# Two weight chunks in one DMA of 1 MB from the second r block on

## The chip, the cores and the metric

The kernel runs on the 8 cores of one Trainium2 chip, as one program with different data on each core. The metric is the device time of the slowest core in microseconds; less is better. Weights come from HBM through 16 DMA engines for each core.

## The reference

One layer of a hybrid decoder, in float32, for a prompt of 512 tokens and 8 sequences of 4 new tokens (D_MODEL 2048, D_FF 5632). What matters here are the products with weights, in this order:

```python
proj = xn @ w_in                       # split into q, k, v, r, a_lr, cb, cc, ch, cu, cv
o_gla = rmsnorm_per_head(gla(q, k, v, loga)) * gla_g * silu(r)
o_conv = cb * conv3(cc * ch)
o_cm = gelu(cu) * (Wm @ layernorm(gelu(cv)) + bias)
h = x + concat([o_gla, o_conv, o_cm]) @ w_out
x = h + (silu(hn @ w_gate) * (hn @ w_up)) @ w_down     # hn = rmsnorm(h)
y = rmsnorm(x) * final_g
```

The outputs are y for prompt and new tokens, the states of the gated linear attention and of the convolution, and the rows of the chunk mixer.

## The kernel before, in words

Each core computes all columns for its own 64 prompt tokens and 4 new tokens, so each core reads all weights, 206 MB on its SyncE queue. The weights are cut into **chunks** of 256 rows by 512 columns (128 partitions x 1024 float32, 512 KB). `BLOCKS` is the order of the blocks of columns: k, cv, q, cc, ch, cb, cu, v0, v1, r0, r1, out0 to out3, then gate0, up0 to gate10, up10, then down0 to down3. A block has 8 chunks (down: 22), 384 in all. The chunks that matter here are r0 from 72, **r1 from 80, out0 from 88**, out1 96, out2 104, out3 112, **gate0 from 120**, up0 128, gate1 136.

Each chunk takes the same way through the engines: SyncE issues its DMA into a raw slot; ScalarE casts it to `w_hi` (line 1099), VectorE forms the rest `w_lo` (line 1554) and counts `lo_ready`; TensorE then makes three products for each of its two halves (lines 446 to 448) and counts `chunk_used`. `w_hi` and `w_lo` are rings of 4. A raw slot is free again once VectorE has read it, so SyncE waits on `lo_ready`. The counter starts with the 8 steps of the x tiles: `lo_ready` n means that chunk n - 9 is split.

There are 30 raw slots, places in SBUF that fall free as the mixing phase ends: 0 to 4 in `raw`, 5 to 12 `raw_room`, 13 and 14 in `early`, 15 and 16 `raw_partner`, 17 to 24 `raw_late`, 25 to 27 in `early`, 28 `raw_gates`, 29 `raw_mixing`. `raw_slots()` (line 84) works out, before the kernel is built, which slot each chunk takes and what SyncE waits for. Before gate0 a chunk takes the slot that fell free first. **From gate0 on** (`PAIRED`) two chunks go in one DMA of 1 MB into two slots that lie side by side (`PAIRS`); slots 4, 27, 28 and 29 have no neighbour and are given up there. After chunk 143 (`SHARED_LAST`) eight more slots are given up, and nine pairs remain, 18 chunks.

SyncE has one queue, in the order of the chunks (line 341), and waits in it: a chunk whose slot is not free holds back all that follow, also those whose slots are free. Nothing else reorders the DMAs. The other engines' order is written by hand and does not depend on the slots.

Of the kernel before, what the change touches and what calls it, by code (L numbers as in the profile page):

```python
# [24 lines left out]
P = 128  # L25
# [8 lines left out]
TX = TP + TO - C  # L34
# [26 lines left out]
FIRST, NCH = {}, 0  # L61
# [5 lines left out]
def last_chunk(block):  # L67
# [11 lines left out]
PAIRS = ((0, 1), (2, 3), *[(ROOM_SLOT[i], ROOM_SLOT[i + 1]) for i in range(0, ROOM, 2)],  # L79
         *[(i, i + 1) for i in range(RAW + ROOM, SINGLE_E, 2)])  # L80
PAIRED = FIRST["gate0"]


def raw_slots():

    comes = [("ms", f"ax{2 * j + 1}", AX_FIRST + 2 * j + 1) for j in range(ROOM)]
    comes += [("ms", f"e{HEADS - 1}", FIRST["cc"] - 1), ("ms", f"e{HEADS - 1}", FIRST["cc"] - 1)]
    comes += [("used", last_chunk("cv") + 1, last_chunk("cv") + 1 + j) for j in range(LAST)]
    late = 4 * [FIRST["v1"]] + [FIRST["v1"] + 6] + 3 * [FIRST["r0"]]
    comes += [("used", c, c) for c in late]
# [4 lines left out]
    for r in range(XCH + NCH):  # L100
        if r - XCH >= PAIRED:
            if r % 2 == 0:
                ready = {slot: (i, after) for i, (slot, after) in enumerate(free)}
                pairs = [p for p in PAIRS if p[0] in ready and p[1] in ready and (r - XCH < SHARED_LAST or p[0] not in SHARED)]
                pair = min(pairs, key=lambda p: max(ready[q][0] for q in p))
                afters = [ready[q][1] for q in pair]
                free = [f for f in free if f[0] not in pair]
                uses[pair[0]] += 1
            slots.append((pair[r % 2], uses[pair[0]], afters if r % 2 == 0 else None))
            if r % 2:  # L110
                free += [(q, ("lo", r + 1)) for q in pair]
            continue
# [33 lines left out]
def build(nc, t):  # L146
    with ExitStack() as ctx:
# [133 lines left out]
        slots = raw_slots()  # L281

        def raw_slot(r):

            slot, use, _ = slots[r]
            if r - XCH >= PAIRED and slot < RAW:
                at = slot // 2 * 2 * CK * TX + slot % 2 * CK * W
                return raw[:].rearrange("p i f -> p (i f)")[:, at:at + CK * W], raw_in[slot // 2 * 2], 16 * use
            places = [raw[:, i, :] for i in range(RAW)] + [room[:, (i + 3) % ROOM, :] for i in range(ROOM)]
            places += [E[:, E_M + i * CK * W:E_M + (i + 1) * CK * W] for i in range(MORE)]  # L290
            places += [partner_room[:, i, :] for i in range(LAST)]
            places += [late[:, i, :] for i in range(ROOM)]
            places += [E[:, E_KT + i * CK * W:E_KT + (i + 1) * CK * W] for i in range(2)]
            places += [E[:, E_U:E_U + CK * W], gates_room[:], mixing_room[:]]
            holder = [a for a, b in PAIRS if slot in (a, b)][0] if r - XCH >= PAIRED else slot
            return places[slot], raw_in[holder], 16 * use

        def raw_pair(r):

            slot = slots[r][0]  # L300
            if slot < RAW:
                return raw[:].rearrange("p i f -> p (i f)")[:, slot * CK * TX:slot * CK * TX + 2 * CK * W]
            if slot < RAW + ROOM:
                at = ROOM_SLOT.index(slot)
                return room[:, at:at + 2, :].rearrange("p i f -> p (i f)")
# [6 lines left out]
            return late[:, slot - LATE:slot - LATE + 2, :].rearrange("p i f -> p (i f)")  # L312

        def acc(name):

# [23 lines left out]
        @block.sync  # L339
        def _(sp):  # L340
            for r in range(XCH + NCH):

                for kind, n in [after for after in slots[r][2] or () if after]:
# [7 lines left out]
                if r - XCH >= PAIRED:  # L351
                    if r % 2 == 0:
                        c = r - XCH
                        src = t["w_gu"][(c - FIRST["gate0"]) // 2] if c < FIRST["down0"] else t["w_down"][(c - FIRST["down0"]) // 2]
                        sp.dma_start(raw_pair(r), src).then_inc(come, 16)
                    continue

                if r < 2 * XCH and r % 2 == 0:
                    sp.dma_start(slot, t["x_t"][r // 2]).then_inc(come, 16)
                    continue  # L360
                c = r // 2 if r < 2 * XCH else r - XCH
                if c < FIRST["out0"]:
# [1311 lines left out]
```

## Time and profile before

| | |
|---|---|
| median of 3 runs | 708.79 us (707.85 to 725.47) |
| the profiled execution | 706.14 us |
| its span, slowest core (core 3) | 704.0 us |
| spans of the 8 cores | 699.3 to 704.0 us |
| mean granted TensorE clock | 0.994 to 0.998 |
| TensorE busy | 664.6 us, 94% of the span |
| DMA over the span | 214.27 MB, mean 304 GB/s |

The profile is of core 3. A time in it counts from the first instruction of the span; the profiled execution's own time is 2.1 us more than its span. Busy time of TensorE is modelled for overlapping matmuls, so its share is not a measure of what it could still do. The DMA share is the mean over 16 DMA engines.

### The profile page before, as it was taken

Reading aid. Unit: us, or ns where it says so; the run is one execution under the profiler, and the core shown is the slowest. Engines: PE = TensorE matmul, PEld = TensorE weight load, DVE = VectorE, ACT = ScalarE, POOL = GpSimd, SP = SyncE. Lnnn points to the kernel's source line nnn. Section 1 sums busy time; section 2 is a strip of 40 time slices with the busy share of each in tenths; the row PEclk is TensorE's granted clock in tenths of the full one; section 3 lists DMA queues with packets and bytes.
Section 4 is the critical chain, followed back from the end, with each engine's and each line's share of the span. In section 5 each row is a group of like instructions: output and inputs, shape, how many; then the busy total and the mean of one; then the engine's idle time right before and its main releaser. Section 6 shows DMA issues by size and latency. Waiting matters only on the chain.

```text
span 704.0 us, 8995 instructions; the slowest of 8 cores (699.3 to 704.0 us)
## 1 busy us (share of the span) xinstructions
PE 664.6 (94%) x3293; PEld 430.4 (61%) x3293; DVE 559.2 (79%) x614; ACT 501.8 (71%) x614; POOL 33.1 (5%) x43
## 2 busy tenths in 40 slices
PE   3999999999999999999999999999998999999995
PEld 3997656788787455656656666655454545455552
DVE  4633887987798699989989999887777877778884
ACT  4558677877757878897778777766666666666664
POOL 0131800000100000000000000000000000000000
PEclk9999999999999999999999999999999999999999
DMA  8998399898899998999999999999999999999971
GB/s 242 313 304 240 94 273 301 272 315 267 247 329 335 332 323 286 331 340 337 325 342 341 338 337 336 337 337 335 332 340 337 336 339 336 340 335 337 331 266 35
DMA packets 39684, 214.27 MB, mean 304 GB/s; under 512 B 4927, under 2 KB 4948, under 8 KB 22286
## 3 DMA queue, kind: packets, MB, share of 16 engines
q1 hardware_dynamic: 37600, 206.11, 88.6%
q0 software_dynamic: 1888, 7.53, 3.7%
q8 instruction: 26, 0.43, 0.3%
q14 instruction: 18, 0.15, 0.1%
q10 hardware_dynamic: 152, 0.06, 0.1%
HBM read 212.52 MB, written 1.16 MB: 304 GB/s over the span
## 4 chain that ended last, share of the span: by engine, by line
PE 44%; DMA 32%; DVE 13%; ACT 7%; issue 3%; DVEq 0%; ACTq 0%; SPq 0%
DMA raw<-w_down_in 17%; DMA raw<-w_gu_in 14%; PE bank L446 14%; PE bank L447 14%; PE bank L448 14%; DVE w_lo L1554 8%; ACT w_hi L1099 4%; DMA vec<-vecs_in 1%; ACT L731 1%; ACT squares L731 1%; DVE early L1235 1%; DVE log_terms L1240 0%; ACT log_terms L731 0%; PE bank L536 0%; PE bank L534 0%
## 5 line engine op out<-in xcount | busy, mean ns | idle before, releaser
L1554 DVE TENSOR_TENSOR w_lo<-raw,w_hi 128x1024 fp32r<-128x1024 f32 x108 | 131.2, 1234 | 44.7 <-ACT w_hi L1099 42.1
L446 PE MATMUL bank<-w_hi,hn 128*68 128x512 f32 x352 | 140.2, 398 | 7.0 <-DVE w_lo L1554 6.3
L1099 ACT CAST w_hi<-raw 128x1024 fp32r<-128x1024 f32 x108 | 111.2, 1048 | 48.5 <-PE bank L448 15.8
L447 PE MATMUL bank<-w_hi,hn 128*68 128x512 f32 x352 | 138.4, 393 | 0.0
L448 PE MATMUL bank<-w_lo,hn 128*68 128x512 f32 x352 | 138.2, 393 | 0.0
L1554 DVE TENSOR_TENSOR w_lo<-raw_room,w_hi 128x1024 fp32r<-128x1024 f32 x83 | 99.4, 1221 | 21.4 <-ACT w_hi L1099 19.2
L1099 ACT CAST w_hi<-raw_room 128x1024 fp32r<-128x1024 f32 x83 | 85.4, 1049 | 33.9 <-PE bank L448 14.0
L1554 DVE TENSOR_TENSOR w_lo<-early,w_hi 128x1024 fp32r<-128x1024 f32 x74 | 88.5, 1222 | 16.9 <-ACT w_hi L1099 14.4
L1554 DVE TENSOR_TENSOR w_lo<-raw_late,w_hi 128x1024 fp32r<-128x1024 f32 x71 | 84.8, 1222 | 15.4 <-ACT w_hi L1099 12.8
L1099 ACT CAST w_hi<-early 128x1024 fp32r<-128x1024 f32 x74 | 75.7, 1048 | 29.1 <-PE bank L448 12.2
L1099 ACT CAST w_hi<-raw_late 128x1024 fp32r<-128x1024 f32 x71 | 72.8, 1049 | 27.6 <-DMA raw_late<-w_gu_in 9.2
L446 PEld LDWEIGHTS bank<-w_hi,hn 128*68 128x68 f32 x352 | 48.6, 138 | 50.3 <-DVE w_lo L1554 18.6
L446 PE MATMUL bank<-w_hi,hid_h 128*68 128x512 f32 x176 | 70.5, 400 | 6.5 <-DVE w_lo L1554 5.9
L447 PE MATMUL bank<-w_hi,hid_l 128*68 128x512 f32 x176 | 69.2, 393 | 0.0
L448 PE MATMUL bank<-w_lo,hid_h 128*68 128x512 f32 x176 | 69.1, 393 | 0.0
L448 PEld LDWEIGHTS bank<-w_lo,hn 128*68 128x68 f32 x352 | 48.5, 138 | 32.5
L447 PEld LDWEIGHTS bank<-w_hi,hn 128*68 128x68 f32 x352 | 48.6, 138 | 28.3
L1554 DVE TENSOR_TENSOR w_lo<-raw_partner,w_hi 128x1024 fp32r<-128x1024 f32 x40 | 48.0, 1222 | 13.2 <-ACT w_hi L1099 12.2
L446 PE MATMUL bank<-w_hi,own 128*70 128x512 f32 x128 | 51.3, 401 | 2.8 <-DVE w_lo L1554 2.7
L1099 ACT CAST w_hi<-raw_partner 128x1024 fp32r<-128x1024 f32 x40 | 41.0, 1049 | 15.2 <-PE bank L448 5.4
L448 PE MATMUL bank<-w_lo,own 128*70 128x512 f32 x128 | 50.6, 395 | 0.0
L447 PE MATMUL bank<-w_hi,own 128*70 128x512 f32 x128 | 50.5, 395 | 0.0
(249 smaller groups left out, 1001.7 us busy)
## 6 DMA issues: line engine op xcount, KB each, us to landing
raw<-w_in_in SPq DMA_DIRECT2D x47, 512.0 KB, 8.3
raw_late<-w_gu_in SPq DMA_DIRECT2D x21, 1024.0 KB, 17.1
raw_room<-w_gu_in SPq DMA_DIRECT2D x20, 1024.0 KB, 17.4
early<-w_gu_in SPq DMA_DIRECT2D x19, 1024.0 KB, 18.6
raw<-w_gu_in SPq DMA_DIRECT2D x19, 1024.0 KB, 19.1
raw_room<-w_down_in SPq DMA_DIRECT2D x10, 1024.0 KB, 24.5
early<-w_down_in SPq DMA_DIRECT2D x10, 1024.0 KB, 24.4
raw_late<-w_down_in SPq DMA_DIRECT2D x10, 1024.0 KB, 24.8
```

The lines of the kernel that those rows point to most:

```text
L446: pe.matmul(out, op_h, mv_h, start=first, stop=False)
L447: pe.matmul(out, op_l, mv_h, start=False, stop=False)
L448: return pe.matmul(out, op_h, mv_l, start=False, stop=last)
L731: return nc.scalar.activation(out, x, func, **kw)
L1099: nc.scalar.copy(w_hi[:, c % RING, :, :].rearrange("p k f -> p (k f)"), w[:, 0:CK * W])\
L1235: chain(v.scalar_tensor_tensor(out=loga[rows, i, :], in0=bank[rows, :], scalar=scale, in1=b_a[rows, :], op0=ALU.mult, op1=ALU.add))
L1554: v.tensor_tensor(w_lo[:, c % RING, :, :].rearrange("p k f -> p (k f)"), w[:, 0:CK * W], f32(w_hi[:, c % RING, :, :].rearrange("p k f -> p ...
```

## The change

Pairs begin at r1 (chunk 80) and not at gate0 (chunk 120). Between the two, `groups()` also offers the four slots without a neighbour (`LONE`) for one chunk each; from gate0 on pairs alone, as before. A pair may only begin at an even chunk, so a chunk with an odd number that follows a lone slot must take a lone slot too. Among the groups that fit, the one whose later slot fell free first is taken. The weights of r1 and of the out blocks are laid out in HBM so that two chunks lie together (8 KB for each partition in place of 4 KB), r1 as a tensor of its own, `w_r`. The number of SyncE's weight DMAs goes down by 17.

```diff
+UNIT = 2
+PAIRED, TAPER = FIRST["r1"], 0
+PAIRS = [(0, 1), (2, 3), *[(ROOM_SLOT[i], ROOM_SLOT[i + 1]) for i in range(0, ROOM, 2)],
+         *[(i, i + 1) for i in range(RAW + ROOM, SINGLE_E, 2)]]
+LONE = [(i,) for i in (RAW - 1, SINGLE_E, SINGLE_A, SINGLE_C)]
+
+
+def groups(c):
+
+    if c < PAIRED or c >= NCH - TAPER:
+        return [(i,) for i in range(SLOTS)]
+    return PAIRS + (LONE if c < FIRST["gate0"] else [])
...
-        slot, after = free.pop(0)
-        uses[slot] += 1
-        slots.append((slot, uses[slot], [after]))
-        free.append((slot, ("lo", r + 1)))
-        for j, (kind, what, chunk) in enumerate(comes):
-            if r - XCH == chunk + 2:
-                free.append((RAW + j, (kind, what)))
+    while len(slots) < XCH + NCH:
+        r = len(slots)
+        c = r - XCH
+        ready = {slot: i for i, (slot, _) in enumerate(free)}
+        fit = [g for g in groups(c) if all(q in ready for q in g) and len(g) <= 2 - r % 2]
+        fit = [g for g in fit if c + len(g) - 1 <= SHARED_LAST or not set(g) & set(SHARED)]
+        group = min(fit, key=lambda g: (max(ready[q] for q in g), -len(g)))
+        afters = [free[ready[q]][1] for q in group]
...
+                elif slots[r][3] is not None:
+                    c = r // 2 if r < 2 * XCH else r - XCH
+                    sp.dma_start(raw_group(r), weights(c, slots[r][4])).then_inc(come, 16)
...
-            "w_in": chunks(win), "w_out": chunks(wo), "w_gu": wgu, "w_down": wdown,
+            "w_in": chunks(win)[:FIRST["r1"]], "w_r": together(chunks(win)[FIRST["r1"]:], UNIT), "w_out": together(chunks(wo), UNIT), "w_gu": wgu, "w_down": wdown,
```

What `raw_slots()` gives before and after at the places that matter (chunk: slots, what SyncE waits for; a bare number is a count of `lo_ready`, "used" one of `chunk_used`):

| chunks | before | after |
|---|---|---|
| 79 | 14: 67 | 14: 67 |
| 80, 81 | 8: 68; 2: 69 | 8+9: 68 and 71 |
| 82, 83 | 16: 70; 9: 71 | 2+3: 69 and 72 |
| 84, 85 | 3: 72; 4: 73 | 4: 73; 29: the mixer's product zc |
| 86, 87 | 10: 74; 29: zc | 17+18: used 64 |
| 88, 89 | 5: 75; 17: used 64 | 19+20: used 64 |
| 90, 91 | 18, 19: used 64 | 10+11: 74 and 77 |
| 92, 93 | 20: used 64; 0: 76 | 28: 78; 27: 83 |
| 94, 95 | 11: 77; 28: 78 | 12+5: 80 and 75 |
| 96, 97 | 6: 79; 12: 80 | 25+26: 81 and 82 |
| 98 to 101 | 81; used 70; 82; 83 | 21+22, 23+24: used 70, 72 |
| 120, 121 | 19+20: 100 and 101 | 10+11: 99 and 100 |
| 122, 123 | 25+26: 107 and 109 | 12+5: 103 and 104 |
| 124, 125 | 21+22: 108 and 111 | 25+26: 105 and 106 |
| 126, 127 | 23+24: 112 and 113 | 21+22: 107 and 108 |
| 144, 145 | 25+26: 132 | 25+26: 133 and 134 |
| 162, 163 | 25+26: 154 | 25+26: 153 and 154 |

SyncE's queue at the change from r1 to out0, before (a row is a DMA or several alike, the name of the weights behind the arrow):

```order
L366 DMA raw_mixing<-w_in_in 128x1024 [waits ms_done]
L366 DMA raw_room<-w_out_in 128x1024 [waits lo_ready]
L366 DMA raw_late<-w_out_in 128x1024 [waits chunk_used] x4
L366 DMA raw<-w_out_in 128x1024 [waits lo_ready]
L366 DMA raw_room<-w_out_in 128x1024 [waits lo_ready]
L366 DMA raw_gates<-w_out_in 128x1024 [waits lo_ready]
```

And after, from chunk 85 to chunk 97:

```order
L371 DMA raw_mixing<-w_r_in 128x1024 [waits ms_done]
L371 DMA raw_late<-w_r_in 128x2048 [waits chunk_used]
L371 DMA raw_late<-w_out_in 128x2048 [waits chunk_used]
L371 DMA raw_room<-w_out_in 128x2048 [waits lo_ready]
L371 DMA raw_gates<-w_out_in 128x1024 [waits lo_ready]
L371 DMA early<-w_out_in 128x1024 [waits lo_ready]
L371 DMA raw_room<-w_out_in 128x2048 [waits lo_ready]
L371 DMA early<-w_out_in 128x2048 [waits lo_ready]
```

The slots of `raw_late` are taken by two chunks at once, and the lone slots 28 (`raw_gates`, chunk 92) and 27 (`early`, chunk 93) stand ahead of the next pairs.

SyncE's queue at the change from out3 to gate0, before:

```order
L366 DMA raw_mixing<-w_out_in 128x1024 [waits lo_ready]
L366 DMA raw_room<-w_out_in 128x1024 [waits lo_ready]
L366 DMA raw_late<-w_out_in 128x1024 [waits lo_ready]
L355 DMA raw_late<-w_gu_in 128x2048 [waits lo_ready]
L355 DMA early<-w_gu_in 128x2048 [waits lo_ready]
```

And after:

```order
L371 DMA raw_mixing<-w_out_in 128x1024 [waits lo_ready]
L371 DMA raw_late<-w_out_in 128x2048 [waits lo_ready] x2
L371 DMA raw_room<-w_gu_in 128x2048 [waits lo_ready] x2
L371 DMA early<-w_gu_in 128x2048 [waits lo_ready]
L371 DMA raw_late<-w_gu_in 128x2048 [waits lo_ready] x2
```

The first pairs of gate0 go to `raw_room` where they went to `raw_late` and `early`. From chunk 162 on both orders take the same slots for the pair at 162 and wait for the same last count at each pair.

## Rows read from the trace of the kernel before

**Rows 1.** The page: the span, and busy time of each engine.
```profile
span 704.0 us, 8995 instructions; the slowest of 8 cores (699.3 to 704.0 us)
PE 664.6 (94%) x3293; PEld 430.4 (61%) x3293; DVE 559.2 (79%) x614; ACT 501.8 (71%) x614; POOL 33.1 (5%) x43
```

**Rows 2.** Chain of waits from 425 us on: start us, us, what.
```profile
430.75 22.60 DMA raw<-w_gu_in
...
656.95 24.22 DMA raw<-w_down_in
```

**Rows 3.** ScalarE's longest wait, 190 to 430 us, then 430 to 690: total, times, longest.
```profile
ACT w_hi L1099 <- PE bank L448: 42.1, 109, 1.5
...
ACT w_hi L1099 <- DMA raw<-w_down_in: 11.5, 9, 1.8
```

**Rows 4.** Stages: length, busy PE, PEld, DVE, ACT, POOL, clock, DMA share, GB/s.
```profile
205.00:255.00 50.00, 47.85 (x267) 31.68 (x267) 39.92 (x53) 37.34 (x51) 0.57 (x1) 1.00 1.00 332
...
270.00:275.00 5.00, 5.00 (x26) 3.13 (x25) 4.85 (x9) 4.47 (x9) 0.00 (x1) 1.00 0.72 232
275.00:280.00 5.00, 5.00 (x24) 2.98 (x22) 4.85 (x6) 4.01 (x5) 1.02 (x2) 1.00 0.95 258
280.00:285.00 5.00, 5.00 (x26) 3.08 (x25) 5.00 (x7) 4.64 (x11) 0.00 (x0) 1.00 1.01 312
285.00:345.00 60.00, 59.63 (x267) 35.63 (x266) 54.56 (x59) 50.75 (x61) 0.00 (x0) 1.00 1.00 337
...
430.00:680.00 250.00, 237.34 (x995) 130.41 (x993) 198.62 (x178) 166.79 (x177) 0.00 (x0) 1.00 1.00 336
```

**Rows 5.** SyncE's issues of chunks 79, 80 and 83: start us, us, DMA.
```profile
193.82 0.33 SPq L366 DMA_DIRECT2D early<-w_in_in  x1
196.40 0.33 SPq L366 DMA_DIRECT2D raw_room<-w_in_in  x1
...
201.69 0.33 SPq L366 DMA_DIRECT2D raw_room<-w_in_in  x1
```

**Rows 6.** SyncE's issues of chunks 92, 95 (lo_ready 78) and 101 (lo_ready 83).
```profile
212.66 0.99 SPq L366 DMA_DIRECT2D raw_late<-w_out_in  x1
...
216.82 0.33 SPq L366 DMA_DIRECT2D raw_gates<-w_out_in  x1
...
224.56 0.33 SPq L366 DMA_DIRECT2D early<-w_out_in  x1
```

**Rows 7.** SyncE's first three issues of gate0, chunks 120, 122 and 124.
```profile
257.65 0.33 SPq L355 DMA_DIRECT2D raw_late<-w_gu_in  x1
270.25 0.33 SPq L355 DMA_DIRECT2D early<-w_gu_in  x1
272.52 0.33 SPq L355 DMA_DIRECT2D raw_late<-w_gu_in  x1
```

**Rows 8.** Issue to landing, us (last), of DMAs at 257.65, 270.25, 193.82, 212.66, 179.68.
```profile
raw_late<-w_gu_in SPq DMA_DIRECT2D x1, 1024.0 KB, 14.9
early<-w_gu_in SPq DMA_DIRECT2D x1, 1024.0 KB, 7.0
early<-w_in_in SPq DMA_DIRECT2D x1, 512.0 KB, 10.4
raw_late<-w_out_in SPq DMA_DIRECT2D x1, 512.0 KB, 12.5
raw_room<-w_in_in SPq DMA_DIRECT2D x1, 512.0 KB, 4.6
```

**Rows 9.** Chunk 162: its issue, and its time from issue to landing.
```profile
333.10 0.33 SPq L355 DMA_DIRECT2D early<-w_gu_in  x1
...
early<-w_gu_in SPq DMA_DIRECT2D x1, 1024.0 KB, 9.6
```

**Rows 10.** ScalarE's casts of chunk 80, and of chunks 91 and 92.
```profile
233.96 1.05 ACT L1099 CAST w_hi<-raw_room 128x1024 fp32r<-128x1024 f32 x1 [1.01 <-PE bank L448]
...
254.06 2.00 ACT L1099 CAST w_hi<-raw_late 128x1024 fp32r<-128x1024 f32 x2 [0.17 <-ACT early L731]
```

More of the change, by code:

```diff
@@ L99, in raw_slots @@
     uses, slots = [0] * (RAW + len(comes)), []
[L100 to L112, printed above, removed]
-        slot, after = free.pop(0)
-        uses[slot] += 1
-        slots.append((slot, uses[slot], [after]))
-        free.append((slot, ("lo", r + 1)))
-        for j, (kind, what, chunk) in enumerate(comes):
-            if r - XCH == chunk + 2:
-                free.append((RAW + j, (kind, what)))
+    while len(slots) < XCH + NCH:
[6 more added lines that the diff above has]
+        afters = [free[ready[q]][1] for q in group]
+        free = [f for f in free if f[0] not in group]
+        uses[group[0]] += 1
+        for i, slot in enumerate(group):
+            slots.append((slot, group[0], uses[group[0]], afters if i == 0 else None, len(group)))
+            free.append((slot, ("lo", r + i + 1)))
+            for j, (kind, what, chunk) in enumerate(comes):
+                if c + i == chunk + 2:
+                    free.append((RAW + j, (kind, what)))
     return slots
@@ L283, in raw_slot @@
         def raw_slot(r):
-            slot, use, _ = slots[r]
-            if r - XCH >= PAIRED and slot < RAW:
+            slot, holder, use, _, _ = slots[r]
+            if slot < 4 and r - XCH >= PAIRED:
                 at = slot // 2 * 2 * CK * TX + slot % 2 * CK * W
-                return raw[:].rearrange("p i f -> p (i f)")[:, at:at + CK * W], raw_in[slot // 2 * 2], 16 * use
-            places = [raw[:, i, :] for i in range(RAW)] + [room[:, (i + 3) % ROOM, :] for i in range(ROOM)]
-            places += [E[:, E_M + i * CK * W:E_M + (i + 1) * CK * W] for i in range(MORE)]
@@ L291, in raw_slot @@
[L291 to L300, printed above, removed]
+                place = raw[:].rearrange("p i f -> p (i f)")[:, at:at + CK * W]
+            else:
+                places = [raw[:, i, :] for i in range(RAW)] + [room[:, (i + 3) % ROOM, :] for i in range(ROOM)]
+                places += [E[:, E_M + i * CK * W:E_M + (i + 1) * CK * W] for i in range(MORE)]
+                places += [partner_room[:, i, :] for i in range(LAST)]
+                places += [late[:, i, :] for i in range(ROOM)]
+                places += [E[:, E_KT + i * CK * W:E_KT + (i + 1) * CK * W] for i in range(2)]
+                places += [E[:, E_U:E_U + CK * W], gates_room[:], mixing_room[:]]
+                place = places[slot]
@@ L301, in raw_pair, with raw_group @@
+            return place, raw_in[holder], 16 * use
+        def raw_group(r):
+            slot, _, _, _, n = slots[r]
+            if n == 1:
+                return raw_slot(r)[0][:, 0:CK * W]
             if slot < RAW:
-                return raw[:].rearrange("p i f -> p (i f)")[:, slot * CK * TX:slot * CK * TX + 2 * CK * W]
+                return raw[:].rearrange("p i f -> p (i f)")[:, slot * CK * TX:slot * CK * TX + n * CK * W]
             if slot < RAW + ROOM:
                 at = ROOM_SLOT.index(slot)
-                return room[:, at:at + 2, :].rearrange("p i f -> p (i f)")
+                return room[:, at:at + n, :].rearrange("p i f -> p (i f)")
@@ L311, in raw_pair, with weights @@
                 return partner_room[:].rearrange("p i f -> p (i f)")
-            return late[:, slot - LATE:slot - LATE + 2, :].rearrange("p i f -> p (i f)")
+            return late[:, slot - LATE:slot - LATE + n, :].rearrange("p i f -> p (i f)")
+        def weights(c, n):
+            for name, first, unit in (("w_down", FIRST["down0"], 2), ("w_gu", FIRST["gate0"], 2), ("w_out", FIRST["out0"], UNIT),
+                                      ("w_r", FIRST["r1"], UNIT), ("w_in", 0, 1)):
+                if c >= first:
+                    at = (c - first) % unit * CK * W
+                    return t[name][(c - first) // unit][:, at:at + n * CK * W]
         def acc(name):
@@ L341, in _ @@
             for r in range(XCH + NCH):
-                for kind, n in [after for after in slots[r][2] or () if after]:
+                for kind, n in [after for after in slots[r][3] or () if after]:
                     if kind == "lo":
@@ L1598, with together @@
     wgu = np.stack([a["w_gate"][0].reshape(D, GU, W), a["w_up"][0].reshape(D, GU, W)], axis=2).reshape(D, 2 * DFF)
[L1599 to L1601 removed]
+    def together(x, unit):
+        return np.ascontiguousarray(x.reshape(-1, unit, P, CK * W).transpose(0, 2, 1, 3).reshape(-1, P, unit * CK * W))
+    wgu, wdown = together(chunks(wgu), 2), together(chunks(a["w_down"][0]), 2)
     ws, bs = a["cm_ws"][0], a["cm_bs"][0]
```

19 lines of the change are left out of this document (removed).

## The prediction

> **What bounds the kernel now.** Start with the page: TensorE shows as busy for 664.6 of the 704.0 us [rows 1], but matmul ends are modelled, so that number says little about the bound. Read the chain of waits next, from 425 us on: it consists of long pieces of DMA, the first from 430.75 us, the last of 24.22 us from 656.95 us, with a cast and a subtraction or two between them [rows 2]. Then ask what the casts of ScalarE (w_hi) wait for, before and after that point. From 190 to 430 us they wait for TensorE, 42.1 us in 109 waits, and the answer has no row in which a cast waits for a DMA; from 430 us on the costliest releasers are weight DMAs, the first of them 11.5 us [rows 3]. So the kernel has two parts: up to about 430 us the compute engines set the pace and weights lie ready, after it the weight stream does.
>
> The table by stages says what that is worth. From 205 us on the 16 DMA engines are busy all the time, at 332 GB/s with DMAs of 512 KB, and at 336 to 337 GB/s with DMAs of 1 MB [rows 4]. The bytes are fixed, so the end of the weight stream, and with it the end of the kernel, lies where the stream's rate and its own idle time put it. **Time that the DMA engines lose at 200 or 270 us is therefore lost at the end as well**, although no cast waits for it then: the weights of chunk 80 are issued at 196.40 us and cast at 233.96, and chunk 92, which landed at 212.66 + 12.5 = 225.2 us, is cast in the row that begins at 254.06 [rows 5, 6, 8, 10]. A stall of SyncE costs nothing to the casts (nearly 30 us of cover) and everything to the stream, as soon as the queue behind it is empty.
>
> There is one such place now. At 257.65 us SyncE issues the first pair of gate0, and the next only at 270.25, as its slots wait for chunk 100 [rows 7]. The first pair lands 14.9 us after its issue, at 272.55, so the second came 2.3 us before the queue's end [rows 7, 8]; that was too late for full rate: 232, 258 and 312 GB/s in three stretches of 5 us, where 337 is usual [rows 4].
>
> **The change part by part.** (1) The old gap goes. The new order needs lo_ready 99 and 100 for chunk 120, 103 and 104 for chunk 122, 105 and 106 for 124: steps of two to four chunks, where the old one went from 101 to 109. The queue holds some 15 us of work there [rows 8], so nothing runs dry. Gain: (337 - 232 + 337 - 258 + 337 - 312) x 5 / 337 = **-3.1 us** [rows 4].
>
> (2) Larger DMAs from chunk 80 to 119. 40 DMAs become 17 pairs and 6 single ones. The 34 paired chunks are 17.8 MB: at 332 GB/s 53.7 us, at 337 GB/s 52.9 us, so **-0.8 us** [rows 4]; the other bound is 0, if the 332 was the mixing phase's other traffic. SyncE's 17 issues less, 0.33 us each [rows 5], cost or gain nothing, as SyncE waits in between.
>
> (3) A first new gap at chunk 80. The pair (8, 9) needs lo_ready 71, where slot 8 alone needed 68. In the trace lo_ready 71 lets a DMA go at 201.69 us instead of 196.40 [rows 5]. The DMA before it, chunk 79, lands at 193.82 + 10.4 = 204.2 us [rows 5, 8]. Without a gap the pair would land 1.049 MB / 337 GB/s = 3.1 us after that, at 207.3. The quickest 1 MB in the rows took 7.0 us [rows 8], which gives 208.7: 1.4 us. Lower bound 0, since in those 7.0 us the pair itself stood 2.3 us behind another; upper bound 3.1 us, the price of the old gap, since the lead of 2.5 us over the queue's end is nearly the old one's 2.3. I take **+1.4 us**, since the next pair follows at lo_ready 72, sooner than after the old gap.
>
> (4) A second new gap at chunk 93. Chunk 92 (slot 28) goes at lo_ready 78, at 216.82 us; chunk 93 has an odd number, so only a lone slot may take it, and the one left is slot 27, which waits for lo_ready 83: 224.56 us [rows 6]. Everything behind it on SyncE's queue, first the pairs of chunks 94 to 100 whose slots are free by then, stands still for 7.7 us. By then the queue is nearly done: chunk 92 lands at 225.2 us before the change, and after it between 225.2 - 0.3 = 224.9 us (ten chunks in larger DMAs so far, no first gap) and 224.9 + 1.4 = 226.3. The quickest 512 KB took 4.6 us [rows 8], so chunk 93 lands at 229.2; without this gap it would land 1.6 us after chunk 92, at 226.5 to 227.9. That is 1.3 to 2.7 us. Low bound 1.1 us (a queue that lasts 0.2 us longer still). High bound: the old gap cost 3.1 us with a lead of 2.3 us, and here the lead is 0.3 to 1.7, so with 0.7 it is 3.1 + 1.6 = 4.7. I take the middle of 1.1 and 4.7, **+2.9 us**, since the price of the old gap shows that a restart costs more than its empty time.
>
> The pairs of chunks 94 to 101 go at once after it, and the queue is full again until gate1. From chunk 162 on both orders name the same waits (lo_ready 154, 156, 158...), so SyncE issues at the same times there. This caps any gain: the pair that goes at 333.10 us lands 9.6 us later [rows 9], against 7.0 at the quickest, so the stream can run at most 2.6 us ahead of today's before SyncE is what it waits for.
>
> A rule of the Trainium skill speaks against this change at (3) and (4). The row shows a pair waiting for its later slot, 5.3 us more [rows 5]. "Perfetto Trace Analysis", section "DMA Optimizations", says that splitting a DMA may let part of it start sooner, and adds that this holds where the DMA engines are generally idle. By that rule alone the sum would be (3) and (4), +4.3 us. The trace agrees with its condition only in part: the engines are full from 205 us on, and what a late pair costs is the dip behind it.
>
> **Sum**: -3.1 - 0.8 + 1.4 + 2.9 = **+0.4 us** on the slowest core, as the stream's end moves by that and what follows the last landing is unchanged. The profiled execution took 706.14 us for its span of 704.0; it would become 706.5. The median of the three runs is 708.79, 2.65 us above the profiled one, so the forecast is 709.2 us. A difference under 2%, some 14 us, can hardly be told from no change by this measurement.
>
> **The rivals.** *The new gaps stay small* (-1 to -2.6 us, 706.2 to 707.8). If the queue is still fed when chunk 80 and chunk 93 arrive, as it would be with (3) at 0 and (4) at 1.1, the sum is -2.8, cut to -2.6 by the cap. For it: the earlier rate of 332 GB/s may hide more delay than I count, so the queue may last longer. Against: 7.7 us without an issue, against 12.6 in the old gap which began with a queue of 14.9 us; here the queue at 216.82 us holds only some 8 us.
>
> *The new gaps cost in full* (+2 to +4.7 us, 710.8 to 713.5, slower than before). One mechanism: the DMA engines run dry behind chunk 92 and come back at 232 and 258 GB/s as they did at 270 us [rows 4]. It decides once the queue ends before the issue at 224.56 us takes hold; (3) at 3.1 and (4) at 4.7 with (1) and (2) give +3.9, without the gain of (2) +4.7.
>
> *Each DMA pays its own fixed time.* Quickest landings are 4.6 us for 512 KB and 7.0 for 1 MB [rows 8]: two single ones in series cost 9.2, a pair 7.0, and 17 pairs would save 17 x 2.2 = 37 us, giving 671 us. Against it: DMAs overlap, and 512 KB pieces already move at 332 GB/s [rows 4]. "DMA: Bandwidth & Descriptors", section "Bandwidth", has this as a rule: batch DMAs to 1 MiB or more. By that rule the trace would have to show a clearly lower rate at 512 KB, and it shows 1.5%.
>
> *The change doesn't do what it says*: the order shows fewer and wider DMAs already, so what is left is that the long wait at gate0 only moves to another queue entry; then +4.3 less 0.8, or 712.3 us.
>
> **How the numbers follow.** The forecast, between -1 and +2 us: 0.55. Small gaps: 0.20. Full gaps: 0.20. Fixed time per DMA: 0.01. No effect at gate0: 0.02. Slower by over 14 us would need that the casts themselves wait in the mixing phase, which nearly 30 us of cover [rows 10] excludes but for a surprise: 0.02. The range reaches from the cap of the gain (706.2, and 1.2 us under that, since the runs differ by so much) to the full gaps: 705.0 to 713.5 us. Faster by over 2%: 0.02, within 2%: 0.95, slower by over 2%: 0.03.
>
> **What the changed profile would show.** Step 1: 270 to 285 us at 330 GB/s or more. Step 2: 337 GB/s in 230 to 255 us. Step 3: the issue of chunk 80 at about 201.7 us, with a dip in the rate some 3 us later. Step 4: no issue from 216.8 to 224.6 us, a DMA share under 0.9 around 225 to 230 us, and single landings 5 us after issue. The chain from 430 us on should be DMA as before, and its first long DMA piece should begin within a few us of 430.75. The prediction is wrong if a cast waits for a DMA before 400 us, if the rate at 225 us doesn't dip, or if the steady rate from 430 us on differs from 336 GB/s, since the 87 MB (258 us x 336 GB/s) that follow would then cost or save.

## The result and the profile after

The changed kernel takes 709.77 us (median of 14 runs, 708.42 to 710.49) against 708.48 us for the kernel before (median of 14), a ratio of **1.0019, 95% interval 1.0011 to 1.0026**. That is about 1.3 us slower. The forecast was 709.2 us and +0.4 us. Both kernels were timed once more against each other on another chip, in the second series below, and there the ratio was 1.0039. A ratio is of those executions alone in which no half of the chip ran at a lower granted clock; the medians are of all.

Its profiled execution took 710.12 us, on core 0 with a span of 707.9 us. The kernel before was shown on core 3, so the rows of the changed kernel are of core 3 too, with a span of 704.6 us against 704.0.

The stages of the changed kernel, core 3 (length, then busy time of PE, PEld, DVE, ACT, POOL, clock, DMA share, GB/s), which answer to [rows 4]:

```profile
205.00:220.00 15.00, 14.15 (x111) 12.54 (x111) 12.67 (x23) 10.10 (x12) 0.56 (x1) 1.00 1.00 306
220.00:225.00 5.00, 5.00 (x37) 4.07 (x36) 4.70 (x7) 2.57 (x4) 0.00 (x0) 1.00 0.97 295
225.00:230.00 5.00, 5.00 (x22) 2.13 (x21) 3.83 (x5) 4.80 (x8) 0.00 (x0) 1.00 0.81 225
230.00:235.00 5.00, 5.00 (x21) 1.94 (x20) 2.70 (x3) 2.54 (x4) 0.00 (x0) 1.00 0.93 330
235.00:255.00 20.00, 18.65 (x83) 11.00 (x81) 15.98 (x19) 17.30 (x26) 0.00 (x0) 1.00 0.99 313
...
270.00:275.00 5.00, 5.00 (x26) 3.13 (x25) 4.85 (x9) 4.58 (x8) 0.00 (x0) 1.00 1.01 347
275.00:280.00 5.00, 5.00 (x24) 2.96 (x22) 4.97 (x5) 3.90 (x4) 1.02 (x2) 1.00 1.00 328
280.00:285.00 5.00, 5.00 (x26) 3.09 (x25) 4.88 (x6) 4.70 (x10) 0.00 (x0) 1.00 0.98 294
285.00:345.00 60.00, 59.63 (x267) 35.63 (x266) 54.59 (x60) 50.70 (x61) 0.00 (x0) 1.00 1.00 337
...
430.00:680.00 250.00, 238.98 (x992) 128.92 (x991) 198.62 (x178) 165.84 (x177) 0.00 (x0) 1.00 0.99 336
```

The old dip at 270 us is gone (347 and 328 where it was 232 and 258). A new one stands at 225 us, and the stream is slow on both sides of it: 306 from 205 to 220 us, 313 from 235 to 255 us. From 285 us on these rows show no difference.

In detail around 200 us: first the changed kernel, then the kernel before, with its rows at 220 and 235 us for comparison:

```profile
200.00:205.00 5.00, 4.80 (x40) 4.44 (x38) 4.75 (x10) 2.13 (x3) 0.00 (x0) 1.00 0.67 240
```

```profile
200.00:205.00 5.00, 4.85 (x41) 4.45 (x39) 4.72 (x11) 2.33 (x3) 0.00 (x0) 1.00 0.96 329
205.00:220.00 15.00, 14.19 (x112) 12.61 (x112) 12.71 (x22) 9.89 (x12) 0.57 (x1) 1.00 1.00 331
220.00:230.00 10.00, 10.00 (x56) 5.97 (x54) 8.53 (x11) 7.60 (x11) 0.00 (x0) 1.00 1.02 347
235.00:255.00 20.00, 18.66 (x83) 11.02 (x81) 16.21 (x19) 17.31 (x26) 0.00 (x0) 1.00 0.99 328
```

So there is a first dip as well, a third of the DMA engines' time over 5 us, and 25 GB/s less for 15 us behind it. Core 3 shows this more sharply than most: as the mean of the eight cores it is 298 GB/s from 205 to 220 us where 316 were, and 318 from 235 to 255 us where 328 were.

SyncE's issues in the changed kernel, core 3, for chunks 80, 82 and 84, then 92 to 94, then gate0 (start us, us, DMA), which answer to [rows 5 to 7]:

```profile
201.99 0.33 SPq L371 DMA_DIRECT2D raw_room<-w_r_in  x1
204.20 2.45 SPq L371 DMA_DIRECT2D raw<-w_r_in  x2
...
217.06 0.33 SPq L371 DMA_DIRECT2D raw_gates<-w_out_in  x1
224.79 0.33 SPq L371 DMA_DIRECT2D early<-w_out_in  x1
225.22 0.37 SPq L371 DMA_DIRECT2D raw_room<-w_out_in  x1
...
256.73 5.46 SPq L371 DMA_DIRECT2D raw_room<-w_gu_in  x2
266.25 0.33 SPq L371 DMA_DIRECT2D early<-w_gu_in  x1
```

And the times from issue to landing of the DMAs at 201.99, 204.20, 217.06, 224.79 and 256.73 us:

```profile
raw_room<-w_r_in SPq DMA_DIRECT2D x1, 1024.0 KB, 6.1
raw<-w_r_in SPq DMA_DIRECT2D x1, 1024.0 KB, 8.1
raw_gates<-w_out_in SPq DMA_DIRECT2D x1, 512.0 KB, 10.6
early<-w_out_in SPq DMA_DIRECT2D x1, 512.0 KB, 6.7
raw_room<-w_gu_in SPq DMA_DIRECT2D x1, 1024.0 KB, 22.8
```

Both stalls stand where they were forecast, to 0.3 us, and at gate0 the queue now holds 22.8 us of work, where 12.6 us without an issue used to follow on a queue of 14.9 us [rows 7, 8].

ScalarE's waits for a DMA, core 3, first from 420 to 430 us, then the longest from 430 to 690 us (total, times, longest), which answer to [rows 3]; before 400 us there is none:

```profile
ACT w_hi L1104 <- DMA early<-w_gu_in: 1.3, 1, 1.3
...
ACT w_hi L1104 <- DMA raw_room<-w_down_in: 12.0, 10, 1.8
```

And the chain of waits, which answers to [rows 2]:

```profile
400.40 22.21 DMA early<-w_gu_in
...
426.16 23.76 DMA early<-w_gu_in
```

The casts meet the stream sooner than before: the chain turns to DMA at 400.40 us, 30 us and one piece ahead of the 430.75 us of the kernel before (on core 0 at 421.13 us). That the stream is late would explain it. The prediction had this piece begin within a few us of 430.75, so this sign was missed. The signs by which it would have been wrong did not appear: no cast waits for a DMA before 400 us, the rate at 225 us dips, and from 430 us on it is 336 GB/s as before.

**All cores at once.** One core of one execution wavers by a microsecond or more, so the experiments are read from a table over all eight. Each chunk's landing is its issue plus its time to landing in the trace; the mean over the eight cores is taken, and the table gives how long the stream needs from one chunk to another, in us. The kernels 1 to 4 ran on a second chip, 5 to 8 on a third, 9 to 12 on a fourth; the last column is the ratio to the kernel before on the same chip.

| kernel | 79 to 92 | 79 to 119 | 119 to 143 | 143 to 171 | 171 to 383 | ratio (95%) |
|---|---|---|---|---|---|---|
| before | 20.8 | 64.4 | 41.8 | 43.7 | 332.9 | 1 |
| changed | 24.6 | 70.8 | 38.7 | 43.6 | 332.1 | 1.0019 (1.0011, 1.0026) |
| 1 no gap at 93 | 25.6 | 67.7 | 38.8 | 44.4 | 329.0 | 1.0011 (0.9998, 1.0024) |
| 2 before, gap at 93 | 20.7 | 69.1 | 39.1 | 42.9 | 328.6 | 1.0029 (1.0016, 1.0042) |
| 3 pairs in halves, 8 KB pitch | 23.9 | 75.9 | 37.5 | 42.7 | 326.1 | 1.0068 (1.0051, 1.0085) |
| 4 pairs from 106, 8 KB pitch | 23.5 | 70.8 | 37.1 | 43.0 | 328.1 | 1.0034 (1.0018, 1.0049) |
| 5 before again | 21.1 | 64.0 | 41.9 | 43.8 | 329.1 | 0.9995 (0.9985, 1.0004) |
| 6 changed again | 24.6 | 70.2 | 38.2 | 43.0 | 329.2 | 1.0039 (1.0026, 1.0052) |
| 7 pairs from 106, 4 KB laid | 21.3 | 64.0 | 38.8 | 47.5 | 328.4 | 1.0010 (0.9997, 1.0023) |
| 8 before, slots longer | 20.9 | 64.1 | 41.8 | 43.2 | 328.9 | 1.0001 (0.9990, 1.0011) |
| 9 as 7, slots longer | 21.7 | 64.7 | 40.4 | 43.9 | 332.8 | **0.9962 (0.9950, 0.9975)** |
| 10 pairs in halves, 4 KB laid | 22.1 | 69.2 | 39.5 | 43.5 | 333.2 | 1.0026 (1.0016, 1.0035) |
| 11 before, gap at 80 | 24.8 | 69.1 | 40.4 | 43.8 | 333.7 | 1.0014 (1.0000, 1.0029) |
| 12 changed, no gap at 93, slots longer | 26.2 | 69.7 | 39.1 | 43.9 | 332.7 | 1.0042 (1.0026, 1.0057) |

The change costs +3.8 us from chunk 79 to 92, +2.6 us from 92 to 119 (46.2 against 43.6), and gives -3.1 us from 119 to 143. From 143 to 383 it regains 0.9 us, so its last chunk is 2.4 us later after chunk 79 than that of the kernel before, whose profiled execution was 2.3 us below its median. Runs 5 and 6, the same two kernels on one other chip, say the same: +3.5, +2.7, -3.7 and -0.7.

### The profile page after: what moved, and what is told of

Its sections match the earlier page's. It is cut to its first block, busy times and chain, and to the rows that moved or that the text cites. A ratio compares the mean times of both kernels' runs of the same rounds, so it can differ in the third digit from the quotient of the medians.

```text
span 707.9 us, 8995 instructions; the slowest of 8 cores (697.8 to 707.9 us)
## 1 busy us (share of the span) xinstructions
PE 665.1 (94%) x3293; PEld 430.0 (61%) x3293; DVE 558.3 (79%) x614; ACT 501.0 (71%) x614; POOL 33.1 (5%) x43
## 4 chain that ended last, share of the span: by engine, by line
PE 43%; DMA 33%; DVE 14%; ACT 7%; issue 3%; SPq 0%; DVEq 0%; ACTq 0%
DMA raw_room<-w_down_in 18%; PE bank L451 13%; PE bank L452 13%; PE bank L453 13%; DMA raw_room<-w_gu_in 11%; DVE w_lo L1559 9%; ACT w_hi L1104 4%; DMA raw_partner<-w_gu_in 3%; DMA raw<-w_in_in 1%; ACT L736 1%; ACT squares L736 1%; DVE early L1240 1%; DVE log_terms L1245 0%; PE bank L541 0%; PE bank L539 0%
## 5 line engine op out<-in xcount | busy, mean ns | idle before, releaser
L1559 DVE TENSOR_TENSOR w_lo<-raw_room,w_hi 128x1024 fp32r<-128x1024 f32 x81 | 96.8, 1222 | 23.6 <-ACT w_hi L1104 21.4
L1104 ACT CAST w_hi<-raw_room 128x1024 fp32r<-128x1024 f32 x81 | 83.1, 1049 | 35.4 <-PE bank L453 12.1
L1559 DVE TENSOR_TENSOR w_lo<-raw_late,w_hi 128x1024 fp32r<-128x1024 f32 x74 | 88.2, 1222 | 19.0 <-ACT w_hi L1104 17.3
L1104 ACT CAST w_hi<-raw_late 128x1024 fp32r<-128x1024 f32 x74 | 75.7, 1048 | 33.1 <-DMA raw_late<-w_gu_in 11.6
L1559 DVE TENSOR_TENSOR w_lo<-early,w_hi 128x1024 fp32r<-128x1024 f32 x74 | 88.3, 1222 | 13.0 <-ACT w_hi L1104 10.4
L453 PE MATMUL bank<-w_lo,hid_h 128*68 128x512 f32 x176 | 69.2, 393 | 0.0
L452 PE MATMUL bank<-w_hi,hid_l 128*68 128x512 f32 x176 | 69.2, 393 | 0.0
```

The costliest lines, as they stand in the source:

```text
L452: pe.matmul(out, op_l, mv_h, start=False, stop=False)
L453: return pe.matmul(out, op_h, mv_l, start=False, stop=last)
L1104: nc.scalar.copy(w_hi[:, c % RING, :, :].rearrange("p k f -> p (k f)"), w[:, 0:CK * W])\
L1559: v.tensor_tensor(w_lo[:, c % RING, :, :].rearrange("p k f -> p (k f)"), w[:, 0:CK * W], f32(w_hi[:, c % RING, :, :].rearrange("p k f -> p ...
```

## The experiments

**1 and 2: the second gap.** Run 1 splits it up in the changed kernel, run 2 puts it into the kernel before. In run 1 chunks 92 and 93 go as a pair and the two lone chunks come behind them; on core 3 SyncE issues at 213.8, 219.6, 220.0 and 223.8 us, so one stall of 7.7 us has become two of 5.8 and 3.8 us, and the rate doesn't dip (347 GB/s from 220 to 230 us).

```diff
-    return PAIRS + (LONE if c < FIRST["gate0"] else [])
+    return PAIRS + (LONE if c < FIRST["gate0"] and c not in (92, 93) else [])
```

> The changed kernel, but no lone slot may be taken for chunks 92 and 93: the pair 12+5 goes there at lo_ready 80, and the lone slots 28 and 27 follow at 94 and 95. SyncE's stall of 7.7 us before chunk 93 becomes two of about 3 and 4.7 us. Theory 'gaps' (the changed kernel's stream is late by its two gaps, and what one gap loses is lost at the end): the second gap's price, 2.9 us or more, mostly goes, so 2 to 3 us less than the changed kernel and 0 to 1.5 us less than before the change (ratio to before 0.998 to 1.000), landings at chunk 119 about 3 us earlier than in the changed kernel. Rival 'cap' (from chunk 144 on nine pairs let the stream run hardly ahead of the kernel before, so being earlier than that is given back): landings at 119 earlier, but the time is that of before, ratio 0.9995 to 1.0005. Rival 'size' (the 1 MB DMAs themselves run slower between 205 and 255 us): no change from the changed kernel, ratio 1.002.

```diff
-        slots.append((slot, uses[slot], [after]))
+        slots.append((slot, uses[slot], [after, ("lo", 83)] if r - XCH == 93 else [after]))
```

> The kernel before, with one more wait: chunk 93 waits for lo_ready 83 as it does in the changed kernel. All DMAs up to gate0 stay at 512 KB, all slots as before. It prices the second gap alone. Theory 'gaps': the stream stands still at 225 us and restarts slowly; the old gap at gate0 stays but its queue is then shorter still, so 2 to 4.5 us slower than before the change (ratio 1.003 to 1.006), landing of chunk 103 about 4 us later. Rival 'size': the gap costs only its empty time of 1 to 2 us, ratio 1.000 to 1.002.

Stages of run 2, core 3, where the kernel before moved 347 GB/s from 220 to 230 us:

```profile
220.00:230.00 10.00, 9.78 (x56) 6.53 (x56) 8.53 (x12) 7.21 (x11) 0.00 (x0) 1.00 0.51 184
235.00:255.00 20.00, 18.66 (x83) 11.02 (x82) 15.25 (x18) 17.34 (x25) 0.00 (x0) 1.00 0.98 325
```

Alone, the gap costs 4.7 to 5.1 us by chunk 119 (69.1 against 64.4 and 64.0), the upper bound of step 4. In the changed kernel, where the first gap has already made the stream late, splitting it up saves 3.1 us of that stage (70.8 to 67.7). In time that gave 1.0011, above the 0.998 to 1.000 that was expected, and too near the changed kernel's 1.0019 to be told from it. The prices of two gaps don't add: each alone costs 4.7 us by chunk 119 (run 11 for the first), both together 6.4. The later the stream, the more of SyncE's stall its queue still covers. In time run 2 lost 0.29%, some 2.0 us, so over half of its 4.7 us came back: 2.7 us of it between chunk 119 and 143, where the old gap opens at fixed lo_ready counts and finds a late stream with more queued.

**3, 4 and 7: size, start and layout.** Run 3 keeps the slot plan and sends each pair of chunks 80 to 119 as two DMAs of 512 KB. Run 4 starts the pairs at chunk 106, so that chunks 80 to 105 take single slots. Both read the halves from the layout of the change, 4 KB pieces at a pitch of 8 KB. Run 7 is run 4 with these chunks laid out singly.

```diff
+        split = len(group) == 2 and c < FIRST["gate0"]
...
+            if split:
+                slots.append((slot, slot, uses[slot], [afters[i]], 1))
```

> The changed kernel with its slots in its order, but every pair from chunk 80 to 119 is issued as two DMAs of 512 KB, each waiting for its own slot alone (the weights lie in HBM as in the changed kernel, so a 512 KB DMA reads 4 KB pieces 8 KB apart). The stall at chunk 93 stays; chunk 80 goes at lo_ready 68. Prediction's step 2: the larger DMAs gave 0.8 us, and the first gap cost 1.4, so 0 to 1 us less than the changed kernel (ratio to before 1.000 to 1.002). Rival 'size': if 1 MB pieces were what made 235 to 255 us slow (313 to 319 GB/s), the rate there is 330 or more here and the time 2 to 3 us less than the changed kernel.

```diff
-PAIRED, TAPER = FIRST["r1"], 0
+PAIRED, TAPER = FIRST["out2"] + 2, 0
```

> The changed kernel with PAIRED at chunk 106: single DMAs in the order of before up to there, pairs from 106 on. By the order of slots there is then no gap at all, neither at chunk 80 nor at 93 nor at 122. Theory 'gaps': the stream is earlier than before the change by the old gap, landings at chunk 143 about 3 us earlier, and the time 2 to 3 us less than before (ratio 0.996 to 0.997). Rival 'cap': landings at 143 about 3 us earlier, but from chunk 144 to 162 SyncE issues no earlier than before, the lead is given back by chunk 171, and the time is that of before (ratio 0.9995 to 1.0005).

```diff
...
-            for name, first, unit in (("w_down", FIRST["down0"], 2), ("w_gu", FIRST["gate0"], 2), ("w_out", FIRST["out0"], UNIT),
-                                      ("w_r", FIRST["r1"], UNIT), ("w_in", 0, 1)):
+            for name, first, unit in (("w_down", FIRST["down0"], 2), ("w_gu", FIRST["gate0"], 2), ("w_out2", PAIRED, 2), ("w_out", FIRST["out0"], 1),
+                                      ("w_r", FIRST["r1"], 1), ("w_in", 0, 1)):
...
```

> The kernel with pairs from chunk 106 on again (no gap by the order of slots), but the weights of chunks 80 to 105 lie in HBM as before the change, each chunk as 4 KB pieces side by side; only those of the paired chunks lie in twos. The version with pairs from 106 on and all of them laid in twos was slower than before by 2.4 us. Theory 'pitch' (reading 4 KB pieces that lie 8 KB apart slows the stream or drives the 16 engines apart): this kernel is 2 to 3 us less than that version, ratio to before 0.999 to 1.000, and the spread between the first and the last of the 16 engines at chunk 119 is 3 us in place of 10. Rival 'no effect of the layout': ratio 1.003 and a spread near 10 again; then it is the order of slots from 106 on.

Both missed what was expected of them. Run 3 was the slowest kernel of all (1.0068), and run 4, which has neither new gap, needed as long for chunks 79 to 119 as the changed kernel (70.8 us). Run 7 has run 4's slots and waits and needed 64.0 us. So the layout alone costs 6.8 us there. In time the two differ by 0.24% (1.0034 against 1.0010), but on two chips, which is little more than one pair of kernels differed by between chips (runs 5 and 6). What the pitch does shows in the 16 DMA engines: the time between the first and the last engine's completion of chunk 119, mean of the cores, is 10.4 us in run 4, 3.4 in run 7 and 2.5 to 3.0 in the kernel before. Why some engines fall behind at that pitch stays open. The changed kernel isn't touched by this in its pairs, which read 8 KB at once; it reads its six lone chunks so, and what that costs was not tried; its 16 engines are 4.2 to 4.4 us apart at chunk 119.

**7 and 8: where a lead goes.** Run 7 has no gap at all and is 3.1 us ahead at chunk 143 (102.8 us after chunk 79, against 105.9 in run 5). At chunk 171 nothing is left of it: 47.5 us for the nine pairs' stretch, where it was 43.8. Its SyncE on core 3, from chunk 144 on, and the stage (mean of the eight cores 304 GB/s, share 0.92), then SyncE in the kernel before:

```profile
302.15 0.33 SPq L371 DMA_DIRECT2D raw_room<-w_gu_in  x1
307.68 0.33 SPq L371 DMA_DIRECT2D early<-w_gu_in  x1
311.91 2.60 SPq L371 DMA_DIRECT2D raw_late<-w_gu_in  x2
...
300.00:345.00 45.00, 44.62 (x199) 26.51 (x198) 40.03 (x41) 38.42 (x44) 0.00 (x0) 1.00 0.91 305
```

```profile
301.29 0.33 SPq L355 DMA_DIRECT2D early<-w_gu_in  x1
304.39 2.76 SPq L355 DMA_DIRECT2D raw_late<-w_gu_in  x2
311.05 0.33 SPq L355 DMA_DIRECT2D raw<-w_gu_in  x1
```

The DMAs of chunks 144 to 148 are issued 4 to 6 us apart in run 7 and land 4.8 to 6.9 us after issue, so the queue is dry: with nine pairs of slots SyncE follows the casts, and the casts have their own pace until 400 us and more. Two things take the lead. From chunk 146 to 160 the new order waits for two counts more of `lo_ready` than the kernel before, in run 7 as in the changed kernel (138 and not 136 for chunk 148), and its DMAs go 2 to 4 us later (chunk 148 at 310.4 us against 306.3 in run 5, mean of the cores). From chunk 162 on both wait for the same counts, and there run 5, the kernel before, has hardly any room itself: chunk 162 lands 6.1 us after its issue. This second one is the cap of the prediction, with next to none of its 2.6 us of room on this chip. Run 8 leaves the kernel before as it is and keeps slots 12, 5, 19 and 20 in use until chunk 255, eleven pairs in place of nine.

```diff
-SHARED = [*ROOM_SLOT[:4], *range(LATE, LATE + 4)]
+SHARED = [*ROOM_SLOT[:2], *range(LATE, LATE + 2)]
...
+LONGER = [*ROOM_SLOT[2:4], *range(LATE + 2, LATE + 4)]
+LONGER_LAST = FIRST["gate8"] + 7
...
+                if name == "hidT7":
+                    act.wait_ge(s["lo_ready"], XCH + LONGER_LAST + 1)
```

> The kernel before, but two of the four shared pairs of slots (12+5 and 19+20) stay in use until chunk 255 and not 143; ScalarE's write of hidT7 waits for them as that of hidT0 does for the others. So eleven pairs and not nine from chunk 144 on. Theory 'cap' (between chunks 144 and 162 the stream has to wait for slots, which takes back any lead): the kernel before stands just at the cap, so a little is gained, ratio 0.998 to 1.000, DMA share from 300 to 345 us up to 1.00. If the cap takes nothing from the kernel before: ratio 0.9995 to 1.0005.

It was 0.6 us quicker between chunk 143 and 171 (43.2 against 43.8) and 1.0001 in time. Without a lead the longer slots are worth nothing.

**5 and 6: the two kernels again**, without an edit.

> The kernel before, unchanged, profiled on the chip of the kernels beside it, so that stages are compared on one chip. Ratio 0.999 to 1.001. By theory 'gaps' its stages from chunk 79 to 119 and from 119 to 143 take some 64 and 42 us of landing time, as in the first trace.

> The changed kernel, unchanged, on the same chip. Ratio 1.001 to 1.003, as measured before. Landing of chunk 119 some 6 us later than in the kernel before, of chunk 143 some 3 us later.

The stages came out alike on both chips. The ratios of one pair of kernels were 1.0019 and 1.0039, so a difference of 0.1 to 0.2% between two ratios here is no finding.

**9: both together.** Run 7 with run 8's longer slots.

> Single DMAs of 512 KB up to chunk 105, pairs from 106 on, weights up to 105 laid out singly (as in the run with pairs from 106 laid singly), and two slot pairs of gate's start (12+5 and 19+20) kept in use until chunk 255 in place of 143. So no new gap, no old gap, and no cap of nine pairs behind chunk 143. Theory (a lead of the weight stream is only given back where nine pairs are left): the 3.4 us that the run without the longer slots led at chunk 143 is now kept at chunk 171 by 2 us or more, and the end is 2 to 4 us earlier than the kernel before, ratio 0.995 to 0.997. Rival (a bound that has nothing to do with slots, such as the engines' drift or the pace of the casts, takes any lead): level at chunk 171 or at the end, ratio 0.999 to 1.001.

Its stages, core 3:

```profile
270.00:275.00 5.00, 5.00 (x27) 3.05 (x26) 4.85 (x8) 4.46 (x9) 0.00 (x0) 1.00 1.03 375
...
300.00:345.00 45.00, 44.64 (x199) 26.50 (x198) 40.11 (x41) 38.42 (x44) 0.00 (x0) 1.00 1.00 337
```

No dip at 270 us, and no cap: 337 GB/s at share 1.00, where run 7 had 305 at 0.91 (330 to 339 on the eight cores, where run 7 had 296 to 309). It takes 705.07 us against 707.89, **a ratio of 0.9962 (0.9950 to 0.9975)**, the only kernel here that beats both others. It rests on four executions. The interval reaches neither run 7's ratio nor run 8's, and the distance to both, 0.4 to 0.5%, is twice what one pair of kernels differed by between chips. Each half alone gave nothing. The lead in the table is smaller than the 2 us or more that were expected at chunk 171: 1.1 us at chunk 143 and 0.9 us at 171 against the first kernel's profile. That profile is a quick execution, with a mean span of 701.7 us over its cores, while the kernel before averaged 703.4 on the fourth chip; against run 11, on the same chip and 1.0014 in time, run 9 is 4.3 us ahead at chunk 171 and 5.2 at 383; but run 11 carries a gap of its own. No profile of the kernel before was taken on the fourth chip, so how much of the 2.8 us of time is the lead that was kept is not shown.

**10: the size alone**, run 3 with `UNIT = 1`, so that the halves lie singly.

> The slot plan of the change, but each pair of chunks 80 to 119 goes as two DMAs of 512 KB, from weights laid out singly in HBM (4 KB pieces that lie one behind the other), each with its own slot's wait. Against the changed kernel this takes away the size of the DMA, and against the earlier split run the 8 KB pitch. Theory (the size counts for little, the pitch made the earlier split run slow): landing of chunk 119 less that of chunk 79 within 1.5 us of the changed kernel's 70 us, and ratio to the kernel before 1.001 to 1.004. Rival (twice as many DMAs cost by themselves): 74 us or more for that stage and a ratio of 1.006 or more, as in the earlier split run.

69.2 us for chunks 79 to 119 and 1.0026, both as with whole pairs. So the pitch had made run 3 slow (75.9), not the number of its DMAs. It is no clean trial of step 2, since each half waits for its own slot only, which eases the first gap (22.1 us to chunk 92 against 24.6).

**11: the first gap alone**, in the kernel before.

```diff
+        slots.append((slot, uses[slot], [after, ("lo", 71)] if r - XCH == 80 else [after]))
```

> The kernel before, with one wait more: chunk 80 also waits until lo_ready is 71, as its pair does in the changed kernel; all other waits and sizes are as before. It gives the price of the first new gap alone. Prediction's step 3: 1.4 us, between 0 and 3.1, seen as a later landing of chunks 87 to 119 than in the kernel before, and a ratio of 1.000 to 1.002. Rival (this gap costs as much as the second, which added 4.7 us when it was tried alone): 4 us or more at chunk 87 and a ratio of 1.003.

```profile
200.00:205.00 5.00, 4.85 (x41) 4.62 (x40) 4.75 (x8) 2.95 (x3) 0.00 (x0) 1.00 0.50 203
205.00:220.00 15.00, 14.57 (x115) 12.82 (x113) 12.68 (x25) 9.43 (x13) 0.56 (x1) 1.00 0.99 288
```

Half of the DMA engines' time is lost over 5 us, and 288 GB/s follow where 331 were (302 and 316 as the mean of the eight cores). Counted from chunk 79, chunk 81 lands 1.8 us later than before (5.1 against 3.3), chunk 83 2.8, chunk 87 3.5, chunk 92 4.0 and chunk 119 4.7 us. So the pair at the gap itself is late by nearly what was forecast, 1.4 us, and more than that is lost on the chunks behind it. The rival is nearer by the stream: 3.5 us at chunk 87, just under its 4. By time, 1.0014 lies between the two, and its interval (1.0000 to 1.0029) decides nothing.

**12: the changed kernel without the second gap, slots longer.**

> The changed kernel without the lone slots for chunks 92 and 93, so that the second gap is gone, and with two slot pairs (12+5 and 19+20) kept in use until chunk 255 in place of 143, so that nine pairs become eleven there. Theory (the first gap and the slow stretch behind it remain, the old gap is gone, no cap behind chunk 143): from chunk 143 to chunk 171 it loses nothing against the changed kernel, and ends level with the kernel before or up to 1.5 us earlier, ratio 0.998 to 1.000. Rival (pairs from chunk 80 on cost in another way as well): later at chunk 143 than the kernel before by 3 us or more, ratio 1.002 or more.

This theory missed. With the first gap in place there is no lead at chunk 143 (108.8 us after chunk 79, against 106.2 before), so the longer slots had nothing to keep, as in run 8. The rival, that pairs from chunk 80 on cost in another way as well, has the ratio on its side (over 1.002) and in the stream nearly the 3 us that it asked for (2.6); it stays open. That its ratio is also above run 1's (1.0042 against 1.0011) is not in its stream: the mean span of its cores is 0.8 us over that of the kernel before, in run 1 it was 1.1. It is in the slowest core, below.

## Why the prediction was right, and where it wasn't

The time came out within 2%, a little slower and inside the range, and each gap stood where it was forecast and for the reason given. Two terms of the sum were off, steps 2 and 3, by 3 us together, and part of that was made good behind chunk 143. That 1.3 us is so near the forecast of 0.4 is therefore partly luck.

- **The bound.** Right: compute paces the casts to 400 us and more, the weight stream after it, at 336 GB/s as before. Too strong was the sentence that time lost at 200 or 270 us is lost at the end as well. Run 3 was 11.9 us late at chunk 119 (75.9 against 64.0 in run 5, on another chip) and only 3.4 us at chunk 383 (482.2 against 478.8). Run 7 gained 3.1 us and lost them all within 28 chunks.
- **Step 1, the old gap, -3.1 us.** Right, and to the tenth by luck (3.7 us between runs 5 and 6): 119 to 143 went from 41.8 to 38.7 us, and 270 to 280 us from 232 and 258 to 347 and 328 GB/s. Only 280 to 285 us stayed clearly under the 330 forecast, at 294. But it keeps its worth only because the new gaps had made the stream late. In run 7, without them, removing the old gap gave the same 3.1 us by chunk 143, and the end nothing.
- **Step 2, larger DMAs, -0.8 us.** Failed in the changed kernel: 235 to 255 us shows 313 GB/s, not 337. The low 313 comes with the second gap, not with the size: run 1, with 1 MB and without that dip, has 347 there (run 2, with 512 KB and the gap, 325), and as the mean of the eight cores 345 where the kernel before has 328. Yet in landings nothing is left of that: chunks 93 to 119 took 42.0 us in run 1 as pairs (its chunk 93 lands 25.7 us after chunk 79) and 42.1 us in the kernel before as single DMAs (22.3). Within them run 1 was 0.9 us quicker from chunk 97 to 111 (21.3 against 22.2) and 0.8 us slower from 93 to 97, where its short stalls are. So size gave nothing here, the other bound of 0, and what it would give without any stall stays open. The row of run 1:

```profile
235.00:255.00 20.00, 18.66 (x82) 11.00 (x81) 16.25 (x20) 17.65 (x26) 0.00 (x0) 1.00 0.99 347
```

- **Step 3, first new gap, +1.4 us.** Mis-sized: the place was right (issue at 201.99, 201.69 forecast; landing 208.10, 208.7 forecast), the price was 3.8 us by chunk 92 in the changed kernel and 4.0 alone, over the upper bound of 3.1. The working stopped at the first pair's landing, and so far it was good: that pair is 1.2 us late (chunk 81 lands 4.5 us after chunk 79, 3.3 before). Behind it the next pair took 8.1 us to land, and the stream ran low for 15 us, by 25 to 43 GB/s on core 3 and by 14 to 18 as the mean of the cores.
- **Step 4, second new gap, +2.9 us.** Right here: +2.6 us from 92 to 119, with step 2's term at nothing. The dip is there (share 0.81 at 225 us), the single landing took 6.7 us, not 5. Alone it would have cost 4.7 us or more (run 2).
- **The rivals.** At chunk 143 the stream was 3.3 us late, and that is the range of *the new gaps cost in full* (+2 to +4.7), not the forecast's. In time 1.3 us is the forecast's range; the second comparison's 1.0039, some 2.7 us, is again the rival's. So the runs don't part the two cleanly. That each DMA pays its own fixed time is out: 17 DMAs less saved nothing.
- **The Trainium skill's rule on splitting** ("Perfetto Trace Analysis", section "DMA Optimizations"). It says that smaller DMAs may let some start sooner, and that the whole may end sooner by this if the DMA engines are generally idle. Two halves with a wait each (run 10) instead of whole pairs brought chunk 92 2.5 us sooner (22.1 against 24.6) and left the time at 1.0026: a sooner start that the queue gave back by chunk 119, to within 1.6 us. That fits the condition of idle DMA engines, since it helped only where they had run dry.
- **The cap.** Of the right kind, but its 2.6 us of room did not exist. The 9.6 us were core 3's; as the mean of the eight cores chunk 162 of the kernel before lands 8.0 us after its issue, and 6.1 on the third chip (run 5). And it begins earlier than at chunk 162: from 146 to 160 the new order waits for two counts more than the old, which the prediction didn't look at.
- **The sum.** With the measured sizes it is +3.8 + 2.6 - 3.1 = +3.3 us at chunk 143; 0.9 us came back behind it. That leaves 2.4 us in the profiles, of which the medians show 1.3; the +0.4 that was forecast lies closer to it than its terms do.

Which of the late stream's engines or waits gives time back behind chunk 171 (332.9 to 332.1 us in the changed kernel, 329.1 to 326.1 from run 5 to run 3) was not tried.

## What to carry to other kernels

Before costing a gap in a saturated stream, look not only at the transfer that waits but at how fast the queue refills behind it; the chunks that follow one by one cost more than the hole. A lead needs room all the way to where it is spent: the gap's removal and the longer slots were each worth nothing and together 0.4%. When an order of slots changes, compare its waits chunk by chunk to the end, not only at the place that is meant to gain. When two DMAs are merged in a list of slots, every odd leftover and every later slot of a pair is a wait that holds back the whole queue, and a layout made for merged DMAs should not be read in halves.

## What the runs showed of the hardware

- **4 KB pieces at 8 KB pitch** made the stream 6.8 us slower over 40 chunks and drove the 16 engines 10.4 us apart (run 4 against run 7, where it was 3.4).
- **A queue that ran dry** did not come back at once: on core 3, 288 GB/s for 15 us behind the first gap alone (run 11), where 331 were, and in the changed kernel 313 for 20 us behind the second, where 328 were, at a share of 0.99 in both. As the mean of the eight cores it is 302 where 316 were, and 318 where 328 were. Why is open.
- **The slowest core moves away from the mean.** The time is the slowest core's, and most kernels with a gap or the 8 KB pitch have their slowest core further from the mean of the eight: over the runs behind each ratio, 3.95 us in the changed kernel and 3.43 in run 6, 4.3 in run 12 and 3.6 in run 2, against 1.4 in run 5, 2.3 in run 7, 2.5 in runs 1 and 9. For the kernel before it was 2.1 to 2.6 on three chips, and since run 5 is the same kernel, this measure wavers by 0.7 by itself. On the third chip 1.5 us of the changed kernel's 2.9 us of mean run time is in the mean of its cores, the other half in this. The cause is open, and run 1, which has a gap and a spread of 2.5, speaks against a simple one.
- **Chips differ**: the kernel before took 708.48, 700.79, 699.77 and 707.89 us on the four, so kernels of different series can be compared by ratio alone.
